# RetNet and gMLP trunk on eight cores: two weight slabs loaded in parts, four bf16 buffers for x1, tables of head 0 first, three slabs later, the scaling of w_out's rows regrouped

**Trace summary.** The page is one execution under the profiler, slowest core; times in us unless marked ns, Lnnn a source line. Parts: engine busy times, 40 slices in busy tenths (PEclk is TensorE's granted clock), DMA queues, the critical chain, the costliest instruction groups (busy, mean ns, idle before and its releaser), DMA issues.

```text
span 1129.9 us, 16463 instructions; the slowest of 8 cores (1119.4 to 1129.9 us)
## 1 busy us (share of the span) xinstructions
PE 1054.1 (93%) x5375; PEld 480.5 (43%) x5482; DVE 752.2 (67%) x1140; ACT 428.9 (38%) x643; POOL 539.7 (48%) x714
## 2 busy tenths in 40 slices
PE   5799999999999999999794999999999999999996
PEld 1244444444444444444341444444444444444442
DVE  1256666766776677858681878655567768656687
ACT  0256555565656555543112333333300233433200
POOL 6256666676667665746231522433332217543422
PEclk9899999999999999999896999999999999999998
DMA  9999999789997998899999989544445646836132
GB/s 162 179 200 237 221 258 228 209 214 262 237 225 193 259 230 213 217 220 276 291 233 261 253 161 166 129 76 75 75 93 169 120 72 98 163 59 102 38 147 80
DMA packets 121254, 200.57 MB, mean 178 GB/s; under 512 B 58064, under 2 KB 66528, under 8 KB 114880
## 3 DMA queue, kind: packets, MB, share of 16 engines
q1 hardware_dynamic: 92528, 102.90, 37.1%
q0 software_dynamic: 8928, 54.66, 29.6%
q10 hardware_dynamic: 19712, 41.95, 11.7%
HBM read 180.53 MB, written 61.01 MB: 214 GB/s over the span
## 4 chain that ended last, share of the span: by engine, by line
PE 70%; DMA 13%; DVE 7%; issue 4%; POOL 2%; SPq 2%; ACT 1%; DVEq 0%; ACTq 0%; POOLq 0%
PE ps L765 17%; PE ps L611 12%; PE ps L717 9%; PE ps L478 8%; PE ps L480 7%; PE ps L502 7%; DMA sb_XT<-xT 3%; DMA sb_csb<-cs 2%; DMA sb_XT<-sb_xb 2%; DMA sb_R<-x 2%; PE ps L542 2%; PE ps L574 1%; PE ps L746 1%; PE ps L575 1%; DVE sb_ropet L991 1%
## 5 line engine op out<-in xcount | busy, mean ns | idle before, releaser
L765 PE MATMUL ps<-sb_XT,sb_slab 128*128 128x512 bf16 x997 | 228.3, 379 | 1.8 <-issue 0.3
L1450 POOL TENSOR_TENSOR sb_YT<-sb_gelu,sb_mixt 128x512 bf16<-128x512 f32 x64 | 82.0, 1281 | 129.0 <-DVE sb_mixt L1237 120.5
L765 PEld LDWEIGHTS ps<-sb_XT,sb_slab 128*128 128x128 bf16 x1024 | 97.4, 98 | 107.8 <-issue 0.9
L478 PE MATMUL ps<-sb_XT,sb_slab 128*128 128x512 bf16 x498 | 125.4, 394 | 16.9 <-DMA sb_slab<-w 12.2
L611 PE MATMUL ps<-sb_slab,sb_gTi 128*128 128x512 bf16 x500 | 117.9, 391 | 8.1 <-DMA sb_gTi<-gscr 7.0
L502 PE MATMUL ps<-sb_slab,sb_XT 128*128 128x512 bf16 x497 | 120.0, 381 | 3.8 <-DMA sb_slab<-w 3.0
L480 PE MATMUL ps<-sb_slab,sb_XT 128*128 128x512 bf16 x468 | 112.5, 379 | 3.1 <-DVE sb_ropet L991 2.3
L1004 DVE SCALAR_TENSOR_TENSOR sb_stu<-sb_stu,ps 128x1024 f32<-128x1024 f32 x64 | 78.0, 1219 | 52.0 <-PE ps L575 52.0
L717 PE MATMUL ps<-sb_slab,sb_XT 128*128 128x512 bf16 x501 | 110.6, 379 | 0.7 <-issue 0.2
L1339 POOL TENSOR_TENSOR sb_gt<-sb_on,sb_sg 128x512 bf16<-128x512 f32 x64 | 81.4, 1273 | 61.2 <-ACT sb_on L832 54.6
L827 ACT ACTIVATE sb_s1b<-sb_stu 128x1024 bf16<-128x1024 f32 x64 | 67.7, 1057 | 112.5 <-DVE sb_stu L1004 112.2
(11 more groups left out here) (154 smaller groups left out, 1698.9 us busy)
## 6 DMA issues: line engine op xcount, KB each, us to landing
sb_slab<-w POOLq DMA_DIRECT2D x44, 1024.0 KB, 15.2
sb_stu<-st SPq DMA_DIRECT2D x64, 512.0 KB, 5.7
ss<-sb_stu ACTq DMA_DIRECT2D x64, 512.0 KB, 6.3
sb_csb<-cs SPq DMA_DIRECT2D x16, 512.0 KB, 6.3
gscr<-sb_gT SPq DMA_DIRECT2D x64, 128.0 KB, 6.0
sb_gTi<-gscr SPq DMA_DIRECT2D x16, 512.0 KB, 7.9
sb_R<-x SPq DMA_DIRECT2D x16, 512.0 KB, 9.2
x1scr<-sb_R ACTq DMA_DIRECT2D x16, 512.0 KB, 8.8
```

The lines of the kernel that those rows point to most:

```text
L478: ins = pe.matmul(pt, col[s % 6][:, i, k, :], XT[:, b, k, :], start=(k == 0), stop=(k == 7))
L765: ins = pe.matmul(pt, col[sl % 6][:, t, k, :], XT[:, 2 * hf + bl, k, :], start=(k == 0), stop=(k == 7))
L1450: pool.tensor_tensor(YT[:, 4 * u[1] + u[2], 512 * u[3]:512 * u[3] + 512], gelu[q % 3][:], mixt[q % 2][:], ALU.mult).then_inc(yt_pool, 1)
```

**Timings so far.**

| what | us |
|---|---|
| median of 3 runs (range) | 1152.13 (1142.5 to 1330.38) |
| the profiled execution | 1131.42 |
| its span, slowest core | 1129.9 (cores 1119.4 to 1129.9) |
| TensorE matmul busy | 1054.1 (93%) |
| VectorE busy | 752.2 (67%) |
| GpSimd busy | 539.7 (48%) |
| ScalarE busy | 428.9 (38%) |

**Computes.**

```python
def _retention_block(q, k, v, s0, lg):
    ...
    scores = jnp.einsum('bihd,bjhd->bhij', q, k) * decay[None]
    o = jnp.einsum('bhij,bjhe->bihe', scores, v)
    cross = jnp.exp((idx[:, None] + 1.0) * lg[None, :])
    o = o + jnp.einsum('bihd,bhde->bihe', q, s0) * cross[None, :, :, None]
    k_dec = k * jnp.exp((L - 1.0 - idx)[:, None] * lg[None, :])[None, :, :, None]
    s1 = jnp.exp(L * lg)[None, :, None, None] * s0 + jnp.einsum('bjhd,bjhe->bhde', k_dec, v)
    return o, s1

def _retention_mixer(x, s0, pos, w_in, gn_gain, w_out):
    ...                       # q, k, v, g = split(x @ w_in); rotary on q and k; scan of the block
    o = ((o - mu) * lax.rsqrt(var + LN_EPS)).reshape(B, L, RET_VW) * gn_gain.astype(jnp.float32)
    y = (jax.nn.silu(g.astype(jnp.float32)) * o).astype(x.dtype) @ w_out
    return y, s1.astype(x.dtype)

def _chunk_mlp_mixer(x, w_in, ln_g, ln_b, w_s, b_s, w_out):
    ...
    u, v, g = jnp.split(x @ w_in, 3, axis=-1)
    u = jax.nn.gelu(u, approximate=False)
    v = _layer_norm(jax.nn.gelu(v, approximate=False), ln_g, ln_b)
    ...
    mixed = jnp.einsum('gij,bcjgd->bcigd', ws, vc) + jnp.transpose(b_s[:, :chunk])[None, None, :, :, None]
    y = u * mixed.reshape(B, L, MLP_WIDTH).astype(x.dtype) * jax.nn.silu(g)
    return y @ w_out, v

# trunk: for each layer, xp = _layer_norm(ALPHA * xp + fp, ...), the same for the samples
```

**Change tried.**

- `tabs` is laid out by head. Its first 260 columns (the decay columns and head 0's mask and cross) are loaded at the start, the other 768 at unit 2, beside `cols`.
- Slabs 3 to 5 are issued at unit 2 (c 0 and 2) and unit 3 (c 0) instead of at the start, behind XT.
- The cos/sin block of the next unit is asked for at c 0 instead of c 2.
- w_out's rows are scaled on VectorE two at a time in the chunks that have no rope work, instead of one in every chunk.
- Slabs 16 and 17 come as four parts each, one part at each of tc 5 to 12, instead of whole at tc 9 and 12.
- `xb` has four buffers, of which the two new ones are used from k = 8 on, once the gated stores are done.
- The second 'set' matmul moves from tc 11 to tc 13, its `spread` from tc 12, 13 to 14, 15, and the last `biased` calls with it.

```diff
-        xb = [at(f"xb{i}", p0 + 24576 + 2048 * i, [128, D], BF16) for i in range(2)]
+        xb = [at(f"xb{i}", (p0 + 24576, p0 + 26624, a0 + 31232, a0 + 33280)[i], [128, D], BF16) for i in range(4)]
...
+        x_slot = [0, 1, 0, 1, 0, 1, 0, 1, 2, 3, 0, 1, 2, 3, 0, 1]
+        x_use = [x_slot[:k].count(x_slot[k]) for k in range(16)]
...
 # TensorE
-                if tc in (8, 11):
-                    i = tc // 10
+                if tc in (8, 13):
+                    i = tc // 13
...
 # ScalarE
             def x1_bf16(k):
-                if k >= 2:
-                    act.wait_ge(x1T_ld[k % 2], 16 * (k // 2))
+                if x_use[k] > 0:
+                    act.wait_ge(x1T_ld[x_slot[k]], 16 * x_use[k])
+                elif k == 8:
+                    for i in range(3):
+                        act.wait_ge(gst[i], 16 * (22 if i == 0 else 21))
                 r = R[r_slot[k]]
-                act.activation(xb[k % 2][:], r[:], AF.Copy)._wait_ge(ln_dve, k + 1).then_inc(xb_act, 1)
+                act.activation(xb[x_slot[k]][:], r[:], AF.Copy)._wait_ge(ln_dve, k + 1).then_inc(xb_act, 1)
...
-                if tc in (9, 10, 12, 13):
+                if tc in (9, 10, 14, 15):
                     for ft in range(4):
-                        spread((0, 4, 8, 12)[(9, 10, 12, 13).index(tc)] + ft)
+                        spread((0, 4, 8, 12)[(9, 10, 14, 15).index(tc)] + ft)
...
 # VectorE
-                    if 13 <= n < NU:
-                        scaled_rows(4 * (n - 13) + c)
+                    if 13 <= n < NU and ia >= 4:
+                        for i in range(2):
+                            scaled_rows(4 * (n - 13) + 2 * (c // 2 if n < NU - 1 else c - 2) + i)
...
 # GpSimd
+            def load_part(i, t):
+                if t == 0:
+                    s, n = slab_free(i - 6)
+                    pool.wait_ge(s, n)
+                cs = slice(t * 1024, (t + 1) * 1024)
+                pool.dma_start(out=slab[i % 6][:, cs], in_=di['w2'][i - 16][:, cs]).then_inc(part_ld[i - 16], 16)
...
-            for i in range(3, 6):
-                load_slab(i)
...
+                    if n == 2 and c % 2 == 0:
+                        load_slab(3 + c // 2)
+                    if n == 3 and c == 0:
+                        load_slab(5)
...
-                if tc in (9, 12):
-                    load_slab(13 + tc // 3)
-                if tc in (10, 11, 13, 14):
+                if 5 <= tc < 13:
+                    load_part(16 + (tc - 5) // 4, (tc - 5) % 4)
+                if tc in (10, 11, 15):
                     for gi in range(2):
-                        biased((0, 2, 4, 6)[(10, 11, 13, 14).index(tc)] + gi)
+                        biased((0, 2, 4)[(10, 11, 15).index(tc)] + gi)
...
 # SyncE's queue
-            sp.dma_start(out=tabs[:], in_=di['tabs']).then_inc(cst_ld, 16)
+            sp.dma_start(out=tabs[:, 0:260], in_=di['tabs'][:, 0:260]).then_inc(cst_ld, 16)
...
+                    if c == 0 and n + 1 < NU:
+                        load_cs(n + 1)
                     if n == 2 and c == 0:
+                        sp.dma_start(out=tabs[:, 260:1028], in_=di['tabs'][:, 260:1028]).then_inc(col_ld, 16)
                         sp.dma_start(out=cols[:], in_=di['cols']).then_inc(col_ld, 16)
...
-                    if c == 2 and n + 1 < NU:
-                        load_cs(n + 1)
```

More of the change, by code:

```diff
@@ L42, in _consts @@
     crossb = np.broadcast_to(cross.reshape(1, H * 128), (128, H * 128))
-    c['tabs'] = np.ascontiguousarray(np.concatenate([kdec16, mask.reshape(128, H * 128), crossb], 1))
+    tabs = np.stack([mask, crossb.reshape(128, H, 128)], 2)
+    c['tabs'] = np.ascontiguousarray(np.concatenate([kdec16, tabs.reshape(128, H * 256)], 1))
     half = 128
@@ L107, in build_program @@
         kdec = tabs[:, 0:4]
-        mask = v3(tabs[:, 4:516], 4)
-        cross = v3(tabs[:, 516:1028], 4)
+        mask = [tabs[:, 4 + 256 * h:132 + 256 * h] for h in range(H)]
+        cross = [tabs[:, 132 + 256 * h:260 + 256 * h] for h in range(H)]
         cols = at("cols", c0 + 4384, [128, 48], F32)
@@ L202, in build_program @@
         slab_ld = [sem(f"slab_ld{i}") for i in range(8)]
+        part_ld = [sem(f"part_ld{i}") for i in range(2)]
         cs_ld = [sem(f"cs_ld{i}") for i in range(2)]
@@ L208, in build_program @@
         r_st = [sem(f"r_st{i}") for i in range(6)]
-        x1T_ld = [sem(f"x1T_ld{i}") for i in range(2)]
+        x1T_ld = [sem(f"x1T_ld{i}") for i in range(4)]
         lnb_ld = sem("lnb_ld")
@@ L340, in slab_need @@
                 return slab_ld[slab_home(i)], 16
-            return slab_ld[i % 6], 16 * (i // 6 + (0 if i % 6 < 2 else 1))
+            if i in (16, 17):
+                return part_ld[i - 16], 64
+            return slab_ld[i % 6], 16 * (i // 6 + (0 if i % 6 < 2 or i > 17 and i % 6 > 3 else 1))
         r_slot = [2, 3, 0, 1, 2, 3, 4, 5, 0, 1, 2, 3, 4, 5, 0, 1] + [k % 4 for k in range(16)]
         r_use = [r_slot[:k].count(r_slot[k]) for k in range(32)]
+        x_slot = [0, 1, 0, 1, 0, 1, 0, 1, 2, 3, 0, 1, 2, 3, 0, 1]
+        x_use = [x_slot[:k].count(x_slot[k]) for k in range(16)]
         def r_before(k):
@@ L714, in tensor_program @@
                         if s == 0:
-                            need((x1T_ld[tc % 2], 16 * (tc // 2 + 1)))
+                            need((x1T_ld[x_slot[tc]], 16 * (x_use[tc] + 1)))
                         for k in range(8):
@@ L965, in masked @@
                     dve.wait_ge(po_full, g - 1)
-                dve.tensor_tensor(scb[g % 2][:], bank[Z][:, 0:128], mask[:, g // 16, :], ALU.mult)._wait_ge(sc_full, g + 1).then_inc(sc_dve, 1)
+                dve.tensor_tensor(scb[g % 2][:], bank[Z][:, 0:128], mask[g // 16], ALU.mult)._wait_ge(sc_full, g + 1).then_inc(sc_dve, 1)
             def state(g):
@@ L1006, in scaled_rows @@
             def scaled_rows(t):
-                if t == 0:
-                    dve.wait_ge(col_ld, 16)
                 w = row4[(12 + t // 4) % 6][:, t % 4, :]
@@ L1126, in vector_program @@
                             dve.wait_ge(cst_ld, 16)
+                        if g == 16:
+                            dve.wait_ge(col_ld, 32)
                         masked(g)
@@ L1181, in vector_program @@
             dve.wait_ge(cb_pool, 8)
+            for i in range(2, 4):
+                dve.wait_ge(x1T_ld[i], 32)
             dve.wait_ge(r_st[4], 32)
@@ L1323, in scaled @@
                     pool.wait_ge(cst_ld, 16)
+                if g == 17:
+                    pool.wait_ge(col_ld, 32)
                 pool.tensor_tensor(qs[g % 2][:], qT[m % 2][:, :, c * 128:(c + 1) * 128],
-                                   cross[:, h, :].unsqueeze(1).to_broadcast([128, 2, 128]), ALU.mult)._wait_ge(rope_pool, 4 * m + 2).then_inc(qs_pool, 1)
+                                   cross[h].unsqueeze(1).to_broadcast([128, 2, 128]), ALU.mult)._wait_ge(rope_pool, 4 * m + 2).then_inc(qs_pool, 1)
             def sample_key(w):
@@ L1404, in gpsimd_program @@
                     sample_key(w + 1)
-                if tc in (9, 12):
-                    load_slab(13 + tc // 3)
-                if tc in (10, 11, 13, 14):
+                if 5 <= tc < 13:
+                    load_part(16 + (tc - 5) // 4, (tc - 5) % 4)
+                if tc in (10, 11, 15):
                     for gi in range(2):
-                        biased((0, 2, 4, 6)[(10, 11, 13, 14).index(tc)] + gi)
+                        biased((0, 2, 4)[(10, 11, 15).index(tc)] + gi)
                 rstd(lmvt[tc % 4], 128, (lmv_dve, tc + 1), lrstd_pool, False)
+            for gi in (6, 7):
+                biased(gi)
             for hf in range(2):
@@ L1520, in x1_T @@
                 sp.wait_ge(xb_act, k + 1)
-                sp.dma_start_transpose(out=XT[:, b, :, c * 128:(c + 1) * 128], in_=xb[k % 2][:]).then_inc(x1T_ld[k % 2], 16)
+                sp.dma_start_transpose(out=XT[:, b, :, c * 128:(c + 1) * 128], in_=xb[x_slot[k]][:]).then_inc(x1T_ld[x_slot[k]], 16)
             def load_ln(li):
```

**Outcome.**

| | before | changed |
|---|---|---|
| median of 4 runs each (range), us | 1147.32 (1139.58 to 1330.38) | 1170.41 (1163.13 to 1175.9) |
| profiled execution, us | 1131.42 | 1163.13 |
| its span, slowest core (cores) | 1129.9 (1119.4 to 1129.9) | 1160.9 (1119.7 to 1160.9) |
| TensorE matmul busy in it | 1054.1 (93%) | 1061.7 (91%) |

A forecast was written before the change was run, and what follows sets the result against it. The prediction took TensorE, busy in 93% of the span, to bound the kernel. Its terms, 18.3 + 2 + 5 - 5 = 20 us, led from 1152 to about 1132 us; predicted 1131 us, range 1114 to 1145.

The forecast's parts named there:

- the rest is off the path: VectorE's rows, scaled in other chunks, were held to be off the path; no time was given to them.
- The 18.3 us for bank Z: First layer's output projection: the second set matmul's wait for ScalarE to read bank Z goes entirely, 18.3 us gained.
- 5 us back as waits for gTi: Output projection: with the DMA engines full, 5 us of the gain return as waits such as gTi's, 7.0 us before.
- The 2 us for a higher clock behind the hole: Granted clock, 0.86 in the 20 us behind the bank Z wait, gives perhaps 2 us more.
- 5 us off the waits for XT, the gate slab and the rotated tile: First 100 us: less tabs and slabs 3 to 5 moved away take 5 us off waits of 3.0, 4.2 and 2.3.
- two units were enough until they are needed: Start: deferred slabs 3 to 5 have two units until needed; no cost was put on them.
- its unlikely case: Its part here: deferred slabs push the state stream back by some 10 us; the whole case, 1160 us, was held unlikely.
- The strongest case on the other side: DMA engines bound the projection; the hole returns as waits for gTi and x1, deferred slabs delay the state stream: 1160 us, unlikely.
- slower by over 2%: Whole kernel: chance 0.04 for slower, beside 0.55 for within 2% and 0.41 for faster by over 2%.

The follow-up runs named there:

- the mended kernel: The kernel before with the second set matmul at tc 13, and slabs 18 to 20 issued ahead of the last two bias adds: 0.9972 (0.9924 to 1.0019) of before.

**Why the prediction was wrong.**

I forecast 1131 us, 1114 to 1145, from some 20 us of gain. The kernel before ran at 1147.32 us in the measurement and the changed one at 1170.41 us, ratio 1.022 (1.0119 to 1.0321).

**The main cause.** The change moves the second set matmul from tc 11 to tc 13, and what follows it on GpSimd, the last two bias adds, lands directly ahead of the issue of weight slabs 18 to 20. The adds take 2.39 us and hold the issue back from 2.2 to 2.5 us after the first matmul of the v stage (the v projection, first stage of the second layer) to 4.5 to 4.7. Moving the set matmul alone, with the work that hangs on it, made the kernel before slower by the whole amount, 1.0208 (1.0077 to 1.0339); the same kernel with the three slabs issued ahead of the two adds took 0.9972 (0.9924 to 1.0019). The two were timed on different chips, but each beside the kernel before, and on two chips kernels of both kinds ran: those with the late issue took 1.0107 to 1.0153 of before, those with the early one 1.0011 and 1.0055. By these timings the order of issue costs the time; the changed kernel itself was not run with the slabs ahead.

That it does so by stalls in the v stage is likely and not fully shown. With the late issue 10 of 32 profiled cores took 67.5 to 86.6 us for a stage of 58 us, with the early one 2 of 32, and those two are of the mended kernel. And in the kernel with the set matmul alone moved, the slowest profiled core had no such stall: it waited 52.5 us for gTi in the projection, which the order of the slabs cannot change. The time is that of the slowest of eight cores, so a stall on one core in some is enough.

The forecast put this at nothing without a reason: it never names the bias adds or what stands behind them, and its clause that the rest is off the path speaks of VectorE's rows alone. The diff showed the move; no row that I had cited showed GpSimd's order at the end of the stage.

**The 18.3 us for bank Z: the step that failed for the gain.** TensorE waited 18.3 us for ScalarE to read bank Z; the prediction took them all off, and gave 5 us back as waits for gTi, the gated outputs that the output projection loads. The wait for bank Z did go. But in the mean of the eight cores it had been 11.7 us, and the wait for gTi grew from 7.2 to 21.3 us, so that 14 us came back where 5 were forecast, and more than had gone. The projection as a whole took 125.6 us in the mean of the cores after 121.8 before. With the four buffers alone the wait for bank Z was 4 to 6 us, that for gTi 11 to 29, and the stage 126.0 us. With the late set matmul and two buffers the same code took 127.6 us in one profile and 119.8 in another, so a gain of 2 us can't be told from none. How the waits for gTi come about can be read on SyncE's queue. Changed kernel, core 2, 582 to 602 us:

```profile
582.05 10.53 SPq L1547 DMA_TRANSPOSE sb_XT<-sb_xb  x1
592.73 0.47 SPq L1529 DMA_DIRECT2D sb_gTi<-gscr  x1
593.36 1.74 SPq L1538 DMA_DIRECT2D sb_R<-x  x1
595.19 6.10 SPq L1547 DMA_TRANSPOSE sb_XT<-sb_xb  x1
601.44 1.27 SPq L1529 DMA_DIRECT2D sb_gTi<-gscr  x1
```

The issue of one transpose takes 10.53 us and that of the next 6.10, and the load of gTi stands behind them in the same queue; issued at 601.44 us, it took 15.89 us more to land. Before, the longest such issue was this, on core 6:

```profile
581.05 15.87 SPq L1521 DMA_TRANSPOSE sb_XT<-sb_xb  x1
```

That transpose landed at 607.1 us, and TensorE's stop for bank Z ended at 609, so that its cost was hidden in that wait. The likely reading is that the two waits had one source, the transfers of this stage, and that the prediction counted the first as if it had its own. "DMA: Bandwidth & Descriptors" of the Trainium skill, section "Issuing engines are not separate DMA queues", says that transfers started from any engine run on the same 16 DMA engines and interleave. The trace fits that and does not prove it: the share of all transfers together was 1.09 from 480 to 650 us before the change.

Also, 18.3 us was the figure of the profiled slowest core. The other seven cores of the same execution waited 9.5 to 14.4 us there, so it was not the price for the kernel.

**The clock.** The 2 us for a higher clock behind the hole did not come: on the slowest core the holes moved to 150 and 700 us, and the low clock with them. TensorE stood still from 690 to 700 us; the granted clock was 0.57 there and 0.50, the lower level of 1.2 GHz, in the next 10 us.

**The start.** I took 5 us off the waits for XT, the gate slab and the rotated tile, 4.2, 3.0 and 2.3 us. On the slowest core after, they are 3.1, 5.2 and none: 1.2 us less in all. The wait for the slab grew, and in the mean of the cores the waits for slabs behind the first 25 us were 5.5 to 5.8 us in every kernel with the new start, 4.3 us before. From 100 to 480 us TensorE's waits for VectorE's running state fell from 4.4 to 1.1 us on the slowest cores, which was not forecast, but waits of 6.2 us for kT, the rotated k, came in.

**The deferred slabs.** Slabs 3 to 5 were issued in units 2 and 3 instead of at the start. The prediction held that two units were enough until they are needed, and named the collision with the state stream only in its unlikely case, with 10 us. The slabs did come in time, but the collision is real: DMA work moved from 60 to 90 us into 90 to 150 us, and single cores then stood up to 28.9 us around 150 us. It is not needed for the loss, and it was not enough for it: with everything of the start changed and the projection as before the kernel took 1.0011 (0.995 to 1.0072), though that rests on three of ten executions and four others took 1162.78 to 1178.94 us. In the changed kernel it adds a further place where a core can fall behind; with the slabs back at the start the ratio was 1.0107 (1.0039 to 1.0175), too close to 1.022 to tell the share. What the deferred slabs cost alone stays open.

**The strongest case on the other side** had the right side, with 1160 us for a measured 1170.41, and two of its steps came true: the hole returned as waits for gTi, and the deferred slabs collided with the state stream. The order on GpSimd was not in it, and I gave slower by over 2% a chance of 0.04. A stage with a DMA share over 1 and a metric that takes the slowest of eight cores deserved more.

**What stays open.** Why a delay of 2.3 us in issuing three slabs is followed by long packets some 25 us later isn't explained. It is not that TensorE no longer stops at tc 11: with that stop put back beside the late set matmul, the kernel took 1.014 (1.0038 to 1.0241). Nor is it that VectorE waits for the two adds: with the slabs ahead of them they ended still later, 5.6 us after the first matmul of the v stage, and the time was back.

**What to carry to other kernels.**

When an operation is moved, follow what hangs on it on every engine, to the next thing that engine issues: here two small adds ahead of three weight loads cost the 2%. Without that the late set matmul gained nothing measurable either (0.9972, 0.9924 to 1.0019). Where the DMA engines are full, a wait that ends with a transfer is not a gain to be taken off; look at what stands behind the same transfers in the same queue. With several cores and the slowest as metric, read all cores of before: a wait that differs from 9.5 to 18.3 us between them is no fixed price, and a further place where a core can stall can raise the time. Do not take a stage's time from one profile: the same projection took 119.8 us in one and 127.6 in another.

**What the runs showed of the hardware.**

- **Long packets.** In the stalls of the v stage several packets at a time take over 4 us (in all traces up to 17.5), where the median packet of a weight slab takes 0.6 us. I counted, in the packet records of the traces, groups of at least four packets over 4 us, not more than 6 us apart: 4 on the eight cores before, 17 in the changed kernel, 24 with the projection as before, 10 with four buffers alone. So their number does not go with the time (24 at a ratio of 1.0011). Of the 186 groups in all eleven profiles 118 began while the first 32 of the 128 packets of a 1 MB slab on GpSimd's queue were starting, by the count of its packets. In the windows of the two stalls they show as a share of 1.22 at 61 GB/s and of 1.64 at 22 GB/s. What holds the packets was not found.
- **The issue of a DMA transpose is not constant.** On SyncE's queue it took 1.2 us at the least, 3.5 us in the median and 11.1 us at the most in the projection of the changed kernel's core 2, up to 15.9 us before, and up to 33.0 us on one core of the kernel with the set matmul alone moved.
- **A small transfer can take long.** The 64 KB of the samples' input landed in 8.0 to 10.1 us on the eight cores before and in up to 36.0 us in the changed kernel.
